# Eight chunks of the experts' activations, computed as three rounded products beside the gates; the last gate store, the loads of x1 and the rows' schedule moved

**Profile.** One profiled execution on the slowest core, in us unless ns is written; L12 is line 12 of the kernel. 1 busy time (PEld: TensorE's weight loads), 2 busy tenths in 40 slices (PEclk: granted clock), 3 DMA queues, 4 the chain that ended last, 5 costly groups with the idle time before them and its releaser, 6 DMA issues.

```text
span 1797.5 us, 26146 instructions
## 1 busy us (share of the span) xinstructions
PE 1726.0 (96%) x9365; PEld 1515.6 (84%) x9365; DVE 1427.4 (79%) x3029; ACT 622.3 (35%) x1032; POOL 460.0 (26%) x510
## 2 busy tenths in 40 slices
PE   7998889999999999979999999999999999999997
PEld 6777664577676588879999999999999999999986
DVE  5887452279999988857888888888888888879977
ACT  5323451211111167743333332333333333333323
POOL 1000000013232300013444444344333333333320
PEclk9999999999999999999999999999999999999998
DMA  8314703132211257688899898988988998888882
GB/s 269 114 66 151 274 1 112 63 106 71 71 60 47 90 164 222 199 256 280 299 313 322 292 317 300 316 305 307 325 309 298 320 314 304 307 300 291 295 309 73
DMA packets 200148, 396.97 MB, mean 221 GB/s; under 512 B 14863, under 2 KB 132653, under 8 KB 198605
## 3 DMA queue, kind: packets, MB, share of 16 engines
q1 hardware_dynamic: 158549, 244.29, 40.4%
q0 software_dynamic: 41472, 151.01, 23.6%
HBM read 359.55 MB, written 34.29 MB: 219 GB/s over the span
## 4 chain that ended last, share of the span: by engine, by line
PE 74%; DMA 4%; DVE 4%; ACT 1%; issue 1%; DVEq 0%; SPq 0%; POOLq 0%; ACTq 0%
PE bank L1525 28%; PE bank L1465 20%; PE bank L1447 10%; PE bank L1399 6%; PE bank L1499 4%; PE bank L1377 3%; DMA vv<-in_v 2%; PE bank L1435 1%; DMA u<-in_v 1%; DMA u<-in_uT 1%; DVE u_low L2031 1%; DVE rows L2097 1%; DMA rows<-in_u_rows,row_u 0%; DVE placed L2051 0%; DVE y L2106 0%
## 5 line engine op out<-in xcount | busy, mean ns | idle before, releaser
L1525 PE MATMUL bank<-p_high,v_high 128*128 128x400 f32 x880 | 303.3, 345 | 4.6 <-DVE v_low L2031 4.5
L1525 PE MATMUL bank<-p_high,v_low 128*128 128x400 f32 x880 | 304.7, 346 | 0.0
L1525 PE MATMUL bank<-p_low,v_high 128*128 128x400 f32 x880 | 304.3, 346 | 0.0
L1465 PE MATMUL bank<-h_high,u_high 128*128 128x400 f32 x768 | 262.9, 342 | 8.9 <-DVE u_low L2031 8.2
L1766 POOL DMA_INDIRECT rows<-in_u_rows,row_u x144 | 196.3, 1363 | 281.5 <-DVE dots L2097 242.4
L1465 PE MATMUL bank<-h_high,u_low 128*128 128x400 f32 x768 | 265.4, 346 | 0.0
L1465 PE MATMUL bank<-h_low,u_high 128*128 128x400 f32 x768 | 263.4, 344 | 0.0
L1766 POOL DMA_INDIRECT rows<-in_v,row_u x144 | 177.4, 1232 | 309.2 <-DVE y L2106 259.8
L1672 ACT CAST p_high<-gel 128x400 fp32r<-128x400 f32 x128 | 66.8, 528 | 338.9 <-DVE gel L2076 335.1
L2031 DVE TENSOR_TENSOR v_low<-vv,v_high 128x1024 fp32r<-128x1024 f32 x110 | 134.7, 1225 | 57.0 <-ACT v_high L1666 48.0
L1447 PE MATMUL bank<-h2T,early 128*128 128x400 f32 x512 | 177.0, 501 | 0.0
(11 more groups left out here) (254 smaller groups left out, 2915.8 us busy)
## 6 DMA issues: line engine op xcount, KB each, us to landing
vv<-in_v SPq DMA_DIRECT2D x110, 512.0 KB
u<-in_uT SPq DMA_DIRECT2D x96, 512.0 KB
gates_kept<-staged SPq DMA_DIRECT2D x10, 2560.0 KB, 9.9
gate<-gates_kept SPq DMA_DIRECT2D x30, 800.0 KB
early<-in_uT SPq DMA_DIRECT2D x32, 512.0 KB, 3.5
w_in_sb<-in_w_in SPq DMA_DIRECT2D x9, 1024.0 KB, 8.1
u<-in_v SPq DMA_DIRECT2D x18, 512.0 KB
wq<-in_w_q SPq DMA_DIRECT2D x16, 512.0 KB, 3.6
```

The costliest lines, as they stand in the source:

```text
L1465: ins = pe.matmul(a_ps[par][:, 0:DT], x[:, par, k], y, start=(z == 0), stop=(z == len(order) - 1))
L1525: ins = pe.matmul(out, x[:, c, at:at + P], y, start=(opens and c == 0 and n == 0), stop=(closes and c == CG - 1 and n == 2))
```

**Starting point.**

| what | value |
|---|---|
| time, median of three | 1794.2 us |
| profiled execution, its own time / its span | 1799.27 / 1797.5 us |
| busy share PE, DVE, ACT, POOL | 96%, 79%, 35%, 26% |
| gates' stage on TensorE, first product to the first product of chunk 32 | 632.17 to 776.46 us |
| one block with a chunk in that stage (689.08 to 704.14 us) | 15.06 us |
| first product of the weighing with v | 809.05 us |
| the eight subtractions of `h_low`, at 773.60 us, together | 3.97 us |
| three loads of x1 and the gain issued | 1729.93 to 1731.33 us |
| next load of v, issued 1733.88, on the chain | 14.75 us |
| granted clock of TensorE in 720-760 / 760-800 / 1740-1760 us | 1.00 / 0.91 / 0.91 |

**Computes.**

```python
def peer(x, w_query, keys1, keys2, exp_u, exp_v):      # x is (T, D)
    q = (xc @ w_query).reshape(PEER_CHUNK, PEER_HEADS, D_QUERY)
    s1 = jnp.einsum('chk,nk->chn', q[..., :HALF_Q], k1)
    s2 = jnp.einsum('chk,nk->chn', q[..., HALF_Q:], k2)
    v1, i1 = lax.top_k(s1, PEER_TOPK)
    v2, i2 = lax.top_k(s2, PEER_TOPK)
    ...
    sc, ci = lax.top_k(cand, PEER_TOPK)
    eid = e1 * N_KEYS + e2
    gate = jax.nn.softmax(sc, axis=-1)
    act = jax.nn.gelu(jnp.einsum('chkd,cd->chk', exp_u[eid], xc))
    out = jnp.einsum('chk,chkd->cd', gate * act, exp_v[eid])

def channel_block(x, g, w_query, keys1, keys2, exp_u, exp_v):
    h = rms_norm(x, g)
    return x + peer(h, w_query, keys1, keys2, exp_u, exp_v)
# and at the end: y = rms_norm(x, final_g)
```

**Change tried.** The eight chunks in the gates' stage (24 to 31) are computed as three products, now in blocks 1 to 8, in halves as before. Their u therefore goes through the two buffers of `u` instead of the four of `early`, each chunk is rounded by ScalarE in the middle of a block and subtracted by VectorE at the start of the next block's batches. h is split ahead of the stage's fourth batch instead of behind its last one; its rounding stands ahead of the exponentials of the gates. The last block's store is cut in two and put behind the loads of chunks 34 and 35. x1 and the gain are read back in six loads, two in each of the last three groups. COUNTS takes two rows from group 23 and one from each of 24 and 25, and gives one more to each of groups 26 to 29. A long diff, cut to its core:

```diff
@@ -72,7 +72,6 @@
 BATCHES = DT // TB
-SPLIT_AT = BATCHES - 2
 HOTS = 3
@@ -94,14 +93,16 @@
 IN_GATES = EARLY - sum(IN_HEADS.values())
+
+WHOLE = EARLY - IN_GATES
 GEL_AT = TOP - RING * DT * 4
-assert 0 < IN_GATES < NB and KT < NB and RING % (CG * GROUPS) == 0
+assert 0 < IN_GATES < NB - 1 and WHOLE % EARLY_BUFS == 0 and RING % (CG * GROUPS) == 0
 ROW_BUFS = 4
 FETCHED = SLOTS + GS * PH * TOPK // P
-COUNTS = [0] + [11] * 12 + [12] + [11] * 10 + [5] * 2 + [4] * 6
+COUNTS = [0] + [11] * 12 + [12] + [11] * 9 + [9] + [4] * 2 + [5] * 4 + [4] * 2
 FIRST = [sum(COUNTS[:g]) for g in range(NG)]
@@ -1198,7 +1199,11 @@
         def early_with(b):
-            return [EARLY - IN_GATES + b] if b < IN_GATES else []
+            return [WHOLE + b - 1] if 0 < b <= IN_GATES else []
+
+        def all_stored(b):
+
+            return 16 * ((NB + 1 - b) // 2 + (b == (NB - 1) % 2))
         def run_parts(group):
@@ -1229,7 +1234,7 @@
             if m >= 2:
-                return u_in[m % 2], 8 * (NK - EARLY) + 16 * (g - WIDE + 1)
+                return u_in[m % 2], 8 * (NK - WHOLE) + 16 * (g - WIDE + 1)
             return v_in[m % 2], 16 * (VS // 2 * WIDE + g - WIDE + 1)
@@ -1270,7 +1275,7 @@
             def load_u(q, par):
-                first = isinstance(q, int) and q < EARLY + 2
+                first = q < WHOLE + 2
                 sp.wait_ge(a_done, q - EARLY_BUFS + 1 if first else q - 1)
@@ -1288,25 +1293,39 @@
                 for q in early_after(n):
-                    load_early(q + EARLY_BUFS)
+                    if q + EARLY_BUFS < WHOLE:
+                        load_early(q + EARLY_BUFS)
+                    elif q + EARLY_BUFS < WHOLE + 2:
+                        load_u(q + EARLY_BUFS, q % 2)
             for b in range(NB):
...
                              ).then_inc(gates_copied[b % 2], 16)
-                sp.dma_start(gates_kept[:, :, b].rearrange("g p n -> p g n"),
-                             staged[:, b % 2].rearrange("p (g c) t -> p g (c t)", c=CG)).then_inc(gates_stored[b % 2], 16)
+                if b < NB - 1:
+                    sp.dma_start(gates_kept[:, :, b].rearrange("g p n -> p g n"),
+                                 staged[:, b % 2].rearrange("p (g c) t -> p g (c t)", c=CG)
+                                 ).then_inc(gates_stored[b % 2], 16)
                 for q in early_with(b):
-                    if q + EARLY_BUFS < EARLY:
-                        load_early(q + EARLY_BUFS)
-                    elif q + EARLY_BUFS < EARLY + 2:
-                        load_u(q + EARLY_BUFS, q % 2)
+                    load_u(q + 2, q % 2)
+            BACK_IN = (TILES + 1) // 2
+
+            def g_from_end(part, gg):
+                return NG - 1 - (GROUPS * part + gg)
+
+            def store_last(half):
+
+                b, gs = NB - 1, slice(half * NG // 2, (half + 1) * NG // 2)
+                sp.dma_start(gates_kept[gs, :, b].rearrange("g p n -> p g n"),
+                             staged[:, b % 2].rearrange("p (g c) t -> p g (c t)", c=CG)[:, gs]
+                             ).then_inc(gates_stored[b % 2], 16)
+
             def load_v(part, gg, m):
...
                     for b in range(2):
-                        sp.wait_ge(gates_stored[b], 16 * ((NB + 1 - b) // 2))
+                        sp.wait_ge(gates_stored[b], all_stored(b))
                 if wide(part, gg) and m >= 2:
@@ -1329,20 +1348,22 @@
                 sp.dma_start(gate[:, gg % 2].rearrange("k b c t -> k (b c t)"), src).then_inc(gate_in[gg % 2], 16)
-            def load_back():
-
-                sp.wait_ge(p_split, CG * GROUPS * (PARTS - 1))
-                sp.wait_ge(x1_stored, 32)
-                sp.dma_start(back[:, 0:4], d.x1[0:SEQ].rearrange("(i p) n -> p i n", p=P)).then_inc(back_in, 16)
-                sp.dma_start(back[0:NS, 4], d.x1[SEQ:T]).then_inc(back_in, 16)
-                sp.dma_start(gf[:], spread(d.gf, [P, D])).then_inc(back_in, 16)
+            def load_back(n):
+
+                if n == 0:
+                    sp.wait_ge(p_split, CG * GROUPS * (PARTS - 1))
+                    sp.wait_ge(x1_stored, 32)
+                if n < TILES:
+                    sp.dma_start(back[0:ROWS[n], n], d.x1[n * P:n * P + ROWS[n]]).then_inc(back_in, 16)
+                else:
+                    sp.dma_start(gf[:], spread(d.gf, [P, D])).then_inc(back_in, 16)
             def group(part, gg):
-                if (part, gg) == (PARTS - 1, GROUPS - 1):
-                    load_back()
                 for what, *at in steps(part, gg):
...
                         load_u(ahead(part, gg, *at), at[0] % 2)
+                        if isinstance(part, int) and part == gg == 0 and at[0] in (2, 3):
+                            store_last(at[0] - 2)
                     if what == "m" and at[0] == 1 and (part, gg) != (PARTS - 1, GROUPS - 1):
@@ -1350,6 +1371,8 @@
                         load_v(*of_group(part, gg, *at))
+                    if what == "w" and at[0] in (2, 3) and g_from_end(part, gg) < BACK_IN:
+                        load_back(2 * (BACK_IN - 1 - g_from_end(part, gg)) + at[0] - 2)
             run_parts(group)
@@ -1436,34 +1459,30 @@
                     ins.then_inc(s_done, 1)
-            def activate_early(q, halves=(0, 1)):
-
-                if 0 in halves:
-                    pe.wait_ge(early_in[q % EARLY_BUFS], 16 * (q // EARLY_BUFS + 1))
-                    if q < 2:
-                        pe.wait_ge(h0s_ready, 2)
-                    wait(pe, acted, q - 1)
-                for k in range(KT // 2 * halves[0], KT // 2 * (halves[-1] + 1)):
+            def activate_early(q):
+
+                pe.wait_ge(early_in[q % EARLY_BUFS], 16 * (q // EARLY_BUFS + 1))
+                if q < 2:
+                    pe.wait_ge(h0s_ready, 2)
+                wait(pe, acted, q - 1)
+                for k in range(KT):
                     ins = pe.matmul(a_ps[q % 2][:, 0:DT], early[:, q % EARLY_BUFS, k], h2T[:, k, P:END],
                                     start=(k == 0), stop=(k == KT - 1))
+                ins.then_inc(a_done, 1)
+
+            def activate(q, par, halves=(0, 1)):
+                if 0 in halves:
+                    pe.wait_ge(u_split, q - WHOLE + 1)
+                    wait(pe, acted, q - 1)
+                    if q == WHOLE:
+                        pe.wait_ge(h_split, KT)
+                for k in range(KT // 2 * halves[0], KT // 2 * (halves[-1] + 1)):
+                    high, low = h_high[:, k], h_low[:, k, P:END]
+                    for n, (x, y) in enumerate(((u_high, high), (u_high, low), (u_low, high))):
+                        ins = pe.matmul(a_ps[par][:, 0:DT], x[:, par, k], y, start=(k == 0 and n == 0),
+                                        stop=(k == KT - 1 and n == 2))
                 if 1 in halves:
                     ins.then_inc(a_done, 1)
-
-            def activate(q, par):
-                pe.wait_ge(u_split, q - EARLY + 1)
-                wait(pe, acted, q - 1)
-                first = isinstance(q, int) and q == EARLY
-                order = [(k, n) for k in range(KT) for n in (0, 1, 2)]
-                if first:
-
-                    order = [x for x in order if x[1] != 1] + [x for x in order if x[1] == 1]
-                for z, (k, n) in enumerate(order):
-                    high, low = h_high[:, k], h_low[:, k, P:END]
-                    if first and n == 1:
-                        pe.wait_ge(h_split, k + 1)
-                    x, y = ((u_high, high), (u_high, low), (u_low, high))[n]
-                    ins = pe.matmul(a_ps[par][:, 0:DT], x[:, par, k], y, start=(z == 0), stop=(z == len(order) - 1))
-                ins.then_inc(a_done, 1)
             def turn_slots():
@@ -1486,7 +1505,7 @@
                 for q in early_after(n):
-                    if q == EARLY - IN_GATES - 2:
+                    if q == WHOLE - 2:
                         turn_slots()
@@ -1500,7 +1519,7 @@
                     for q in early_with(t // GB):
-                        activate_early(q, (t // (GB // 2) % 2,))
+                        activate(q, q % 2, (t // (GB // 2) % 2,))
             pe.wait_ge(g_taken, DT // GT)
@@ -1616,6 +1635,8 @@
                     gelu(q)
+            for k in range(KT):
+                nc.scalar.copy(h_high[:, k], h2T[:, k, P:END]).then_inc(h_rounded, 1)
             act.wait_ge(shifted, 2)
@@ -1627,17 +1648,15 @@
             def round_u(q, par):
-                act.wait_ge(u_in[par], 8 * (q - EARLY - par) + 16)
+                act.wait_ge(u_in[par], 8 * (q - WHOLE - par) + 16)
                 nc.scalar.copy(u_high[:, par], u[:, par]).then_inc(u_rounded, 1)
...
             whole(0)
-            gelu(EARLY - IN_GATES - 1)
+            gelu(WHOLE - 1)
             for b in range(NB):
-                if 0 < b <= KT:
-                    nc.scalar.copy(h_high[:, b - 1], h2T[:, b - 1, P:END]).then_inc(h_rounded, 1)
                 for at in range(0, GB, GT):
@@ -1648,10 +1667,10 @@
```

(19 more changed lines are left out.)

**Predicted.** TensorE was taken to bound the kernel, with VectorE becoming the limit in the gates' stage. Gains of 5 + 3 + 5 + 1 - 0.5 = 13.5 us gave 1780.7 us, 8 times in 10 between 1774 and 1787.

**Outcome.** Change in run time: +0.74%.

The kernel with the change takes 1809.0 us (median of four, 1806.4 to 1810.9) against 1794.2 us; the ratio is 1.0074, 95% interval 1.0055 to 1.0093. It is slower, by about 13 us, where 13.5 us less were forecast. The experiments' ratios are against this second set, and a ratio in this document is the recorded one, not the quotient of two medians.

The account below looks back on a forecast made before the run.

Parts of the forecast that it names:

- TensorE's saving, 8.2 us for eight chunks: Gates' stage: a chunk of three products costs TensorE 4.35 us instead of 5.38 us, 8.2 us over eight chunks.
- VectorE as the stage's limit, 138 to 140 us in all: Gates' stage: VectorE's batches and subtraction take 13.9 us a block; with h's splitting, about 138 to 140 instead of 144.3 us.
- The late load of u: u queued behind each block's store holds up ScalarE, then VectorE, over 2 us in eight blocks; about 1800 us; slower 0.03.
- Behind the stage, 3 us from putting the last store behind the loads of u: Chunks 32 to 36, behind the gates' stage: waits for u behind the last 2.5 MB store shrink, 3 us gained.
- That later pressure: Behind the gates' stage: store, v and the first rows arrive later and closer together; no separate size given.
- Fewer rows in groups 23 to 25, 1 us gained: Group 23, as the forecast put it: fewer rows there may give 1 us.
- A fifth row in groups 26 to 29, 0.5 us lost: Groups 26 to 29: a fifth row brings VectorE close to TensorE's pace and may cost 0.5 us.
- The end, 5 us from spreading the reading back of x1: Kernel's end: reading back x1 holds a load of v for 14.75 us; spread over three groups, 5 us gained.
- the 5 that were counted: Gates' stage: the net gain counted, 5 us, with VectorE limiting it at about 138 to 140 instead of 144.3 us.

Follow-up runs that it names:

- second set: 25 runs of the kernel before, unchanged, taken with the experiments: median 1797.8 us, 1793.6 to 1801.8.

**Why the prediction was wrong.**

**The main cause.** The change made the stage that builds the gates 20 us longer, 164.4 instead of 144.4 us, through waits around the eight loads of u that now pass through two buffers, ScalarE's rounding and VectorE's subtraction. VectorE stood 27.4 us in nine waits for the rounded part. Two things made these waits: VectorE's program reaches the subtraction about 2 us before ScalarE's program is through with the rounding, and u itself is late, as its load is issued behind a store of 2.5 MB. With the subtraction moved two batches later in VectorE's program and the load of u issued ahead of the block's 2.5 MB store, and nothing else altered, these waits were zero, the stage took 136.2 us and the kernel 1779.6 us, 0.86% less than before the change instead of 0.74% more.

**TensorE's saving, 8.2 us for eight chunks: right.** The forecast took a chunk of three rounded products at 4.35 us against 5.38 us in plain float32. After the change half a chunk stands on the chain for 2.19 us, where the plain one stood for 2.69: eight chunks, 8 us. The Trainium skill, "FP8 and Floating Point Precision", section "TensorE Precision Notes", says that true float32 takes four passes through the array. An estimate by that page, with one pass for each rounded product, leaves three of four passes, 4.0 of 5.38 us; the trace shows 4.35, so it agrees only roughly.

**VectorE as the stage's limit, 138 to 140 us in all: the step that failed.** The forecast added the durations on VectorE, five batches of about 2.55 us and one subtraction of 1.22 us, and read 13.9 us a block from the sum. The sum is right, as the kernel with both moves shows with 13.80 us a block. But it holds only if VectorE never stands still, and the forecast put this wait at nothing: it did not ask where ScalarE's program stood when VectorE reached the subtraction. VectorE works ahead of TensorE. At 709.62 us it had written all 40 tokens of the block, while TensorE, at the second 20 since 707.78 us with 0.24 us a token, was at about the 28th (an estimate from these times). ScalarE's rounding stands behind the copies of banks that follow TensorE's products. So VectorE arrived first, every time, with u long there or not: by 0.6 us in the first block, by 2.5 to 4.2 us in the others. With the load alone moved ahead of the store ScalarE never waited for u, and VectorE still waited 18.7 us (2.2 to 2.4 us in eight of the nine blocks), at 16.13 us a block. An engine that is almost full cannot make such a wait good, so it went into the time whole: 12.7 + 1.22 + 2.88 = 16.8 us, and the copies of the gates at 699.63 and 716.40 us are 16.77 us apart; in blocks where the wait was 4.2 us they are 18.1 us apart. The granted clock of TensorE fell to between 0.92 and 0.97 in the first 120 us of the stage, but it does not set the pace: from 750 us on it was 1.00, and the copies at 751.30 and 768.23 us are still 16.93 us apart. The Trainium skill, "Trainium Architecture — The Big Picture", section "Inside one NeuronCore", has each engine run its own instruction stream and meet the others only through semaphores; the trace agrees: each of the nine subtractions began only when ScalarE's rounding was done. A sum of busy times does not say when two streams meet.

**The late load of u: named, but as the unlikely case.** The forecast's way to the slow side was a load queued behind the store that holds up ScalarE and then VectorE by over 2 us a block, and a late last store that starves the group behind the stage, at about 1800 us; it gave slower a chance of 3%. The first half came, with the load as one of two causes: the load alone issued ahead of the store shortened the stage by 8.7 us. The second half did not, as the stretch behind the stage gained. Issued behind the store, u was on the chain for 10.46 to 11.81 us. In the trace of before the bank copy behind which the rounding now stands ran 10.3 us after its block's first product (746.94 and 736.68 us), and blocks 1 us shorter leave less. The trace of before had the number: a store took 9.9 us to land and a load of u behind it 9.8 to 10.0 us. With four buffers nobody waited for that; the change left two. With the subtraction alone moved two batches later, ScalarE's wait for this load was 21.2 us, and the stage took 152.1 us. The Trainium skill, "DMA: Bandwidth & Descriptors", section "Two DMAs through the same engine are not ordered", says that descriptors within one queue of one DMA engine start in order. The trace agrees: issuing the load ahead of the store took ScalarE's wait for u from 7.6 us to zero and the store's own landing from 9.9 to 11.9 us.

**Behind the stage, 3 us from putting the last store behind the loads of u: right.** The waits for u behind the last store shrank; up to the load of the gates of group 4 the kernel after made up 2.8 us. It had made up 4.7 us by the first load of gates and gave 1.8 back, behind a load of v that stood on the chain for 11.90 us and a fetch of the first rows that stood there for 8.10 us. That later pressure is what the forecast had named.

**Fewer rows in groups 23 to 25, 1 us gained: too small. A fifth row in groups 26 to 29, 0.5 us lost: right.** Between the loads of the gates of groups 24 and 26 the kernel after gained 3.6 us. TensorE's waits for VectorE's `v_low` fell from 3.6 to 1.6 us there, and the 24 products behind the long wait, which had taken 6.19 us (clock 0.79 in the window of 1604 to 1612 us), took 4.4 us at the full clock. Between the gates of groups 26 and 31 the change lost 0.4 us.

**The end, 5 us from spreading the reading back of x1: right.** From the gates of group 31 to the first store of the output 5.9 us were gained. With the end's loads and the rows' schedule alone changed the kernel took 1790.6 us, 0.2% to 0.46% less than before, so together these two are worth 4 to 8 us.

The sum of the forecast, 1780.7 us, is thus close to the time of this change with the subtraction later and the load earlier (1779.6 us measured), and not the time of the change as it stood. That the two lie within about 1 us is in part luck. Without the waits the stage took 136.2 us, 8.2 less than before and not the 5 that were counted, and the kernel before itself lay between 1793.6 and 1801.8 us.

**What to carry to other kernels.**

When work is split between two engines that run at different leads, place each half by where both programs stand at that moment, not by where the data is first needed: put the consumer as late as its own consumer allows, and the producer early. A sum of busy times is a floor; before trusting it, ask of each new wait which engine arrives first, and by how much. When a change reduces the number of buffers, look up how long the load really takes where it is issued (behind a store of 2.5 MB here, 10.5 to 11.8 us) and hold it against the time the smaller ring leaves. And when two waits stand one behind the other, try both repairs together as well as each alone.

**What the runs showed of the hardware that was not expected.**

A load of 512 KB issued right behind a store of 2.5 MB stood on the chain for 10.46 to 11.81 us. Issued first, it was never waited for in blocks of 13.80 us, and the store landed 11.9 to 12.6 us after its issue instead of 9.9; ScalarE never waited for the store in those blocks. Two waits in one loop did not add up: removing one gave 12.3 us, removing the other 8.7, removing both 28.2 us.
